# Scores of a differential attention: one fp32 matmul per head half against three fp32r matmuls on high and low parts

## The edit

The turned queries and keys are kept twice: a high part in fp32r (`dqh`, `dkh`), copied by ScalarE, and a low part in fp32r (`dql`, `dkl`), which VectorE makes by subtracting the high part from PSUM, in three operations of 128x512 a round. A score is three fp32r matmuls for each head half (high by high, low by high, high by low) in place of one fp32 matmul. ScalarE copies the keys in two operations of 128x512 where it had one of 128x1024. VectorE's new `take_turned` stands behind its split of unit 2. `dqkt_ready`, which TensorE awaits before it writes those PSUM banks again and before it takes scores, is counted by VectorE, twice a round. The semaphore `lam_loaded` is merged into `kdif_loaded`.

```diff
--- before.py
+++ after.py
@@ -287,8 +287,8 @@
 
         dqk = area(0, 4, 512)
         drot = area(8, 2, 512)
-        dqt = area(12, 2, SEQ)
-        dkt = area(14, 2, TOK)
+        dqh, dkh, dql, dkl = (split_area(name, kb, n).rearrange("p (h n) -> p h n", h=2)
+                              for name, kb, n in (("dqh", 12, 2 * SEQ), ("dkh", 14, 2 * TOK), ("dql", 71, 2 * SEQ), ("dkl", 73, 2 * TOK)))
         dvs = [area(18, 4, 256), area(40, 4, 256)]
         dpr = area(22, 2, 4, TOK)
         dpt = area(60, 2, 4, SEQ)
@@ -435,7 +435,7 @@
         z_loaded, z_used = [sem("z_loaded0"), sem("z_loaded1")], sem("z_used")
         mix_loaded, causal_loaded = sem("mix_loaded"), sem("causal_loaded")
         out_stored = sem("out_stored")
-        lam_loaded = sem("lam_loaded")
+        dqkt_high = sem("dqkt_high")
         exp_done = sem("exp_done")
         nmax_ready = sem("nmax_ready")
         prob_ready = sem("prob_ready")
@@ -1211,7 +1211,7 @@
             def score(i, h, t):
 
                 if (h, t) == (0, 0):
-                    pe.wait_ge(dqkt_ready, i + 1)
+                    pe.wait_ge(dqkt_ready, 2 * i + 2)
                     pe.wait_ge(emptied, values_group[0])
                 elif score_bank(i, h, t) == 0:
                     if i:
@@ -1219,9 +1219,10 @@
                 else:
                     pe.wait_ge(dexp_done, 4 * i + (2 if (h, t) == (1, 0) else h + t))
                 b = heads_v + score_bank(i, h, t)
-                for c in range(2):
-                    r = slice(64 * c, 64 * c + 64)
-                    mm = pe.matmul(ps[:, b + c, :], dqt[r, h, t * P:(t + 1) * P], dkt[r, h, :], start=True, stop=True)
+                for n, (q, k) in enumerate(((dqh, dkh), (dql, dkh), (dqh, dkl))):
+                    for c in range(2):
+                        r = slice(64 * c, 64 * c + 64)
+                        mm = pe.matmul(ps[:, b + c, :], q[r, h, t * P:(t + 1) * P], k[r, h, :], start=n == 0, stop=n == 2)
                 mm.then_inc(dscored, 1)
 
             def turn_dprob(i, h, b):
@@ -1261,7 +1262,7 @@
 
                 g = G.next()
                 if i:
-                    pe.wait_ge(dqkt_ready, i)
+                    pe.wait_ge(dqkt_ready, 2 * i)
                     if i > 1:
                         pe.wait_ge(dpt_ready, 2 * i - 2)
                 else:
@@ -1338,7 +1339,7 @@
 
 
                 G.next()
-                pe.wait_ge(dqkt_ready, DH // 2)
+                pe.wait_ge(dqkt_ready, DH)
                 pe.wait_ge(dpt_ready, DH - 2)
                 for s in range(2):
                     base = S.next() * SLOTS
@@ -1374,8 +1375,8 @@
                     if j == 1:
                         turn_qk(i)
                     elif i and j == 2:
-                        pe.wait_ge(dqkt_ready, i + 1)
                         for h in range(2):
+                            pe.wait_ge(dqkt_ready, 2 * i + 1 + h)
                             turn_dprob(i - 1, h, heads_q + 2 * h)
             score(LAST, 0, 0)
             values(LAST - 1)
@@ -2230,8 +2231,9 @@
             def take_turned(i):
 
                 act.wait_ge(dqk_turned, i + 1)
-                T.mark(act.activation(dqt, ps[:, heads_q, :].rearrange("p (h n) -> p h n", h=2), ACT.Copy, scale=DD ** -0.5), act_own)
-                T.mark(act.activation(dkt, ps[:, heads_q + 1:heads_q + 3, :], ACT.Copy), dqkt_ready)
+                T.mark(act.activation(dqh, ps[:, heads_q, :].rearrange("p (h n) -> p h n", h=2), ACT.Copy, scale=DD ** -0.5), dqkt_high)
+                for h in range(2):
+                    T.mark(act.activation(dkh[:, h, :], ps[:, heads_q + 1 + h, :], ACT.Copy), dqkt_high)
 
             def exponents(i, h, t):
 
@@ -3268,8 +3270,7 @@
             par.base += 2
 
 
-            vec.wait_ge(kdif_loaded, 16)
-            vec.wait_ge(lam_loaded, 64)
+            vec.wait_ge(kdif_loaded, 16 * 5)
             for z in range(2):
                 own(vec.tensor_tensor(lamq[:, z, :], lamq[:, z, :], lamq[:, 2 + z, :], ALU.mult))
                 T.mark(vec.tensor_reduce(lamt[:, z:z + 1], lamq[:, z, :], AX.X, ALU.add), (vec_own, exp_arg)[z])
@@ -3298,6 +3299,15 @@
                 act_read()
                 tick(qk_rot)
                 tick(emptied)
+
+            def take_turned(i):
+
+                vec.wait_ge(dqkt_high, 3 * i + 1)
+                T.mark(vec.scalar_tensor_tensor(out=dql, in0=ps[:, heads_q, :].rearrange("p (h n) -> p h n", h=2), scalar=DD ** -0.5,
+                                                in1=dqh, op0=ALU.mult, op1=ALU.subtract), vec_own)
+                for h in range(2):
+                    vec.wait_ge(dqkt_high, 3 * i + 2 + h)
+                    T.mark(vec.tensor_tensor(dkl[:, h, :], ps[:, heads_q + 1 + h, :], dkh[:, h, :], ALU.subtract), dqkt_ready)
 
             def take_v(i):
 
@@ -3368,6 +3378,7 @@
                     attend_early(i - 1, 512)
                 take_qk()
                 split(units=range(0, 3))
+                take_turned(i)
                 if i == LAST:
                     take_v(i)
                 split(units=range(3, 4))
@@ -3897,7 +3908,7 @@
             store_gate(9)
             pool.wait_ge(ada_stored, 16 * 4)
             for z, name in enumerate(("diff_lq1", "diff_lq2", "diff_lk1", "diff_lk2")):
-                pool.dma_start(lamq[:, z, :], a[name].to_broadcast([P, DD])).then_inc(lam_loaded, 16)
+                pool.dma_start(lamq[:, z, :], a[name].to_broadcast([P, DD])).then_inc(kdif_loaded, 16)
             pool.wait_ge(unit_used, S_DIF * SLOTS + 1)
             load_gates(1, 1, 2, 1)
             pool.wait_ge(unit_used, S_UP1 * SLOTS + 1)
```

## The program it belongs to

```python
def diff_attend(q1, q2, k1, k2, v, lam):
    scale = d ** -0.5
    def one(qs):
        a, c = qs
        s1 = jnp.einsum('bhqd,bhkd->bhqk', a, k1).astype(jnp.float32) * scale
        s2 = jnp.einsum('bhqd,bhkd->bhqk', c, k2).astype(jnp.float32) * scale
        p = jax.nn.softmax(s1, axis=-1) - lam * jax.nn.softmax(s2, axis=-1)
        return jnp.einsum('bhqk,bhkv->bhqv', p.astype(v.dtype), v)
    ...

lam = exp(sum(lq1 * lk1)) - exp(sum(lq2 * lk2)) + lam_init
yx = (rms_norm(diff_attend(...), subln_g) * (1.0 - lam_init)) @ w_out
```

## Where the time went without the edit

| what | value |
|---|---|
| time, median of 3 runs | 1793.3 us (1792.73 to 1793.34) |
| profiled execution: time, span | 1789.4 us, 1787.5 us |
| PE busy | 1754.1 us (98%) |
| DVE busy | 1160.8 us (65%) |
| ACT busy | 845.1 us (47%) |
| granted TensorE clock, mean | 0.998 |
| chain that ended last | PE 93%, ACT 3%, DVE 2%, issue 1% |
| 995 to 1111 us (116 us): PE, DVE, ACT busy | 113.06, 69.94, 64.91 us |

### Its profile

The page is one execution under the profiler, slowest core; times in us unless marked ns, Lnnn a source line. Parts: engine busy times, 40 slices in busy tenths (PEclk is TensorE's granted clock), DMA queues, the critical chain, the costliest instruction groups (busy, mean ns, idle before and its releaser), DMA issues.

```text
span 1787.5 us, 26212 instructions
## 1 busy us (share of the span) xinstructions
PE 1754.1 (98%) x9819; PEld 1489.0 (83%) x9819; DVE 1160.8 (65%) x1532; ACT 845.1 (47%) x1232; POOL 85.3 (5%) x160
## 2 busy tenths in 40 slices
PE   7999999999999999999999999899999999999998
PEld 6778788787788888888888888899889887879987
DVE  5867767676477788644356556666675695775555
ACT  5344343442565433333245556665555646554454
POOL 3010010100000110000000000000001000000000
PEclk9999999999999999999999999999999999999999
DMA  9654555545265576332323222455556554546664
GB/s 338 223 157 146 170 155 163 162 143 171 77 247 177 156 218 188 118 97 88 113 83 97 81 76 87 156 188 180 185 176 193 168 155 153 190 137 207 183 190 128
DMA packets 155406, 282.39 MB, mean 158 GB/s; under 512 B 12923, under 2 KB 86771, under 8 KB 155184
## 3 DMA queue, kind: packets, MB, share of 16 engines
q1 hardware_dynamic: 138672, 223.69, 39.7%
q0 software_dynamic: 16640, 57.42, 10.7%
HBM read 276.83 MB, written 4.23 MB: 157 GB/s over the span
## 4 chain that ended last, share of the span: by engine, by line
PE 93%; ACT 3%; DVE 2%; issue 1%; SPq 1%; DMA 0%; DVEq 0%; ACTq 0%
PE ps L623 29%; PE ps L624 28%; PE ps L625 28%; PE ps L944 1%; PE ps L951 1%; PE ps L1245 1%; PE ps L1224 1%; PE ps L901 1%; PE ps L772 0%; DMA raw<-in_ret_w_in 0%; PE ps L975 0%; SPq L530 0%; ACT arena L2421 0%; PE ps L1235 0%; ACT wh L1719 0%
## 5 line engine op out<-in xcount | busy, mean ns | idle before, releaser
L2630 DVE TENSOR_TENSOR wl<-raw,wh 128x1024 fp32r<-128x1024 f32 (+1 forms) x381 | 445.9, 1180 | 360.1 <-ACT wh L1719 357.9
L1719 ACT ACTIVATE wh<-raw 128x1024 fp32r<-128x1024 f32 (+2 forms) x377 | 384.8, 1026 | 577.9 <-PE ps L625 565.6
L623 PE MATMUL ps<-uh,wh 128*128 128x256 f32 (+1 forms) x1360 | 435.4, 320 | 6.7 <-DVE spare L2652 4.2
L625 PE MATMUL ps<-uh,wl 128*128 128x256 f32 (+1 forms) x1360 | 432.4, 318 | 0.0
L624 PE MATMUL ps<-ul,wh 128*128 128x256 f32 (+1 forms) x1360 | 432.3, 318 | 0.0
L623 PE MATMUL ps<-wh,uh 128*128 128x512 f32 (+1 forms) x772 | 289.6, 375 | 0.0
L623 PEld LDWEIGHTS ps<-uh,wh 128*128 128x128 f32 x1360 | 259.4, 191 | 28.9 <-issue 8.1
L624 PE MATMUL ps<-wl,uh 128*128 128x512 f32 (+1 forms) x772 | 282.3, 366 | 0.0
L625 PE MATMUL ps<-wh,ul 128*128 128x512 f32 (+1 forms) x772 | 282.1, 365 | 0.0
L625 PEld LDWEIGHTS ps<-uh,wl 128*128 128x128 f32 x1360 | 259.4, 191 | 17.3
L624 PEld LDWEIGHTS ps<-ul,wh 128*128 128x128 f32 x1360 | 259.5, 191 | 16.7
(11 more groups left out here) (368 smaller groups left out, 1626.7 us busy)
## 6 DMA issues: line engine op xcount, KB each, us to landing
raw<-in_ffn_w_up SPq DMA_DIRECT2D x176, 256.0 KB
arena<-in_ada_w POOLq DMA_DIRECT2D x80, 512.0 KB, 4.3
raw<-in_w_in SPq DMA_DIRECT2D x60, 512.0 KB
raw<-in_ret_w_in SPq DMA_DIRECT2D x48, 512.0 KB
raw<-in_ffn_w_down SPq DMA_DIRECT2D x40, 512.0 KB
raw<-in_ret_w_out SPq DMA_DIRECT2D x32, 512.0 KB
raw<-in_w_up SPq DMA_DIRECT2D x32, 512.0 KB
raw<-in_w_down SPq DMA_DIRECT2D x32, 512.0 KB
```

Source lines behind the costliest of these rows:

```text
L623: pe.matmul(o, lh, rh, start=first, stop=False)
L625: return pe.matmul(o, ll, rh, start=False, stop=last)
L1719: T.mark(act.activation(wh[:, j, 0:size], raw[:, j, 0:size], ACT.Copy), hi_done)
L2630: T.mark(vec.tensor_tensor(wl[:, j, 0:size], raw[:, j, 0:size], wh[:, j, 0:size], ALU.subtract), lo_done)
```

## On the chip

Change in run time: +1.1%.

The changed kernel takes 1810.99 us (median of 4 runs, 1808.54 to 1813.92), the kernel before 1793.01 us on the same chip: ratio 1.0106, 95% interval 1.0094 to 1.0118. The medians are 18 us apart; the interval stands for 17 to 21 us. The direction was forecast; the time lies above the forecast range.

The account below looks back on a forecast made before the run. TensorE was taken as the bound, busy 113.06 of 116 us where the change acts. 13.5 us of waits less 3 us of scores gave plus 10.5 us: 1803.8 us, 8 times in 10 between 1798 and 1809 us.

Parts of the forecast that it names:

- 3.9 us of idle TensorE in each of rounds 1 to 3, 1.7 us in round 0: Before the probability transposes (round 0: the next projection), TensorE waits for VectorE's low parts: 13.5 us of waits.
- Minus 3 us for the scores: Six fp32r matmuls per score call, likely overlapping, take 0.9 us instead of about 1.1 us, over 16 calls.
- Nothing behind gives this back: Work behind the waits recovers none of the idle TensorE time, since TensorE stays the limit.
- The counter-case: Moved-up work hides the bank wait, score halves overlap fully: only 6 us gain, 1788 us; faster by over 0.2%: 0.05.

## Looking back

### Why the prediction was right in its direction and too low by 7 us

The forecast was 1803.8 us, 8 times in 10 between 1798 and 1809 us; the kernel takes 1811.0 us, 18 us more than before (ratio 1.0106, interval 1.0094 to 1.0118). The numbers of the rounds below are distances between the same instruction of ScalarE (its first copy of the turned queries) in one round and the next, up to the head projection behind the last round; they come from one profiled execution of each kernel.

The main cause of the loss: VectorE makes the low parts of queries and keys only behind the low part of weight unit 2 (the third of the four units in which the next weights arrive), which itself waits for TensorE and then for ScalarE, and TensorE may not write the probabilities' transposes into those PSUM banks before. TensorE stands idle for 3.7 us in each of rounds 1 to 3 and 1.4 us in round 0, and the low clock that came with each of the three long ones made the waits dearer by half. With the same operations put one place earlier in VectorE's order, before the low part of unit 2, and nothing else changed, the kernel took 1791.25 us, ratio 0.9995 to the kernel before (0.9986 to 1.0005).

- **"3.9 us of idle TensorE in each of rounds 1 to 3, 1.7 us in round 0": right.** Between the kernel whose wait was filled with unused matmuls and the one with the low parts made earlier, both at full clock in the rounds, the four rounds differ by 1.69, 3.90, 3.91 and 3.86 us, 13.4 us in all; the prediction had 13.5. It came from following one engine's program order with the durations of its trace: the end of the split, plus operations of 0.6 to 0.7 us, against the start of what waits.
- **"Minus 3 us for the scores": the right size on the engine, about half of it in the time.** A call fell from 1.06 to 0.90 us (0.9 was taken), 2.6 us over 16 calls. With the three passes in place of the old scores but no low parts made and the old waits kept, the rounds became 1.7 us shorter, and the kernel took 1791.80 us, ratio 0.9997 (0.9988 to 1.0007), which can't be told from no gain. In the last round, where TensorE waits for VectorE between the scores, the four calls gave back only 0.05 us.
- **The step that failed: the sum had no term for the clock.** "Nothing behind gives this back" was right, but the idle stretches also cost something behind them. Within each of the three long ones the granted clock fell to its lower level, 1.2 GHz, and stayed there for 3.4 or 6.8 us, and transposes that take 1.7 us took 3.3 us. Keeping TensorE busy through the wait with 32 matmuls that nothing reads, and changing nothing else, kept the clock of the rounds at 1.00 and took 6.4 us off them; the kernel took 1805.3 us in place of 1811.0 us. Sum: 13.4 for the waits, 6.4 for the clock, less 1.4 for the scores (the gain of the rounds where the low parts were made earlier), 18.4 us. These three are the steps from one kernel to the next and so add up to the whole by construction; that the whole is right is shown by the medians, 18.0 us apart. The forecast of 10.5 us was this sum without the middle term and with 1.6 us too much for the scores.
- **The trace of the kernel before had the term.** The averages hid it (mean clock 0.998), but the stretch from 1111 to 1140 us shows 0.94, and cut finer it shows what happened:

```profile
1134.20 0.72 PE L749 MATMUL ps<-ident,arena 128*128 128x128 f32 x4 [2.69 <-DVE arena L2773]
1134.71 3.56 PE L772 MATMUL ps<-ident 128*128 128x128 f32 x16
```

```profile
1135.00:1140.00 5.00, 5.00 (x34) 5.00 (x33) 4.13 (x9) 3.54 (x9) 0.00 (x0) 0.69 0.11 32
```

  TensorE was idle for 2.69 us, and then, busy again, ran 16 transposes in 3.4 us. The profiled execution of the kernel with the low parts made earlier has the same wait without the low clock, and there the same 16 transposes take 1.8 us:

```profile
1133.86 0.66 PE L749 MATMUL ps<-ident,arena 128*128 128x128 f32 x4 [2.69 <-DVE arena L2775]
1134.35 1.95 PE L772 MATMUL ps<-ident 128*128 128x128 f32 x16
1136.14 0.60 PE L749 MATMUL ps<-ident,arena 128*128 128x128 f32 x4
```

  Three forecast idle stretches, each longer than that one, should have been given such a price. With 1.7 us for one low stretch of 3.4 us (an estimate: half of it, since the work in it takes twice as long), three of them make 5 us, and the forecast would have been 1809 us, 2 us from the measured time. That idle time is followed by half rate is also what the Trainium skill says, in "TensorE: Matmul & The Clock Gate", Part 1; these runs agree, with 1.2 GHz behind each of the three waits (and behind the 2.69 us above) and a granted clock of 1.00 where they were filled.
- **The counter-case**, that the order of VectorE costs less because other work moves up, did not occur: the last unit of the value projection, which does not need the low parts of queries and keys, ran behind the wait and the transposes and not in it. (Its 1788 us is also a rounding off: 6 us less than 1793.3 us is 1787 us.)

### What to carry to other kernels

When an operation is added to an in-order engine, its place in the order decides more than its length: 2 us of operations a round cost 3.9 us a round behind a split that waits for two engines, and nothing one place earlier, in a gap that was there. A forecast of new idle time on TensorE needs a second term, for the work that then runs at the lower clock. Its size can be estimated from the places in the trace where the engine already idles, and it needs a range of its own: here it came to 5 or 6 us on 13 us of waits, and seems to have been nearly missing in one execution. And a shorter operation pays only where nothing else ends the wait behind it.

### What the runs showed of the hardware

- In the profiled execution of the changed kernel, idle stretches of 3.7 us brought the lower clock in all three rounds, for 6.8, 3.4 and 6.8 us; in that of the kernel with the old scores and the new waits for 6.8, 3.4 and 3.4 us, with the same waits. The 1.4 us of round 0 brought none in either. So the price of one and the same wait differed, from 1.5 to 2.5 us, and one execution of the latter kernel had a mean clock of 0.997 with the waits in place.
- Shorter idle stretches brought the lower clock in some executions and not in others, whatever the kernel. All six profiled executions have the wait of 2.7 us behind the rounds: in four of them the clock fell within it or less than 1 us behind its end (as in the kernel before, from 1134.7 us on), in two it did not fall there. Of the six waits of 2.3 us ahead of the rounds (953 to 957 us), two had a low stretch of 3.4 us behind them.
- Work that nothing reads can pay for itself: 32 matmuls inside each of the three waits made the kernel 5 to 6 us faster than leaving TensorE idle (1805.3 us against 1811.0 us).
- fp32r matmuls of 64 rows ran two at a time on the two row halves, also with three passes accumulating into each of two banks: 0.24 us for a pair of 512 columns, where one matmul of 128 rows and 512 columns takes 0.23 us.
